# Per-expert gather, 22 weight slots and an earlier router in a two-block transformer kernel

## The edit

- Ranking: after each round of eight, the eight values are replaced (before, not after the last round), and the chosen are those that hold the replacement value. The threshold, the count and the scan over ties go away, in the router and in the attention of block one.
- `merge`: the logits of both token tiles are made here, with the router's weights as the stationary operand in four column groups, and a small product that adds the groups. The squares, root and table load for the second tile are here too. The shift's part of the logits is summed by VectorE first. One more pair of tiles (slots 16, 17) is issued once the gates have been used.
- Ring: 22 slots in place of 20; `router` issues four pairs.
- The gather of all experts at once, with its split of the tokens into two parts, goes away; each expert's 32 tokens are gathered in `expert`, those of expert e+1 within the down-projection of expert e. VectorE's loop over experts is unrolled.

```diff
-def rank_round(nc, ch, sc, wk, top, r, count):
+def rank_round(nc, ch, sc, wk, top, r):
     ch(nc.vector.max(top[:], src))
-    if r < count // 8 - 1:
-        ch(nc.vector.match_replace(out=wk, in_to_replace=top[:], in_values=src, imm_value=-3e38))
-def mark_ranked(nc, ch, sc, top, sel, cnt, count, ones):
...
+    ch(nc.vector.match_replace(out=wk, in_to_replace=top[:], in_values=src, imm_value=TAKEN))
...
 softmax_units, rank_keys:
                 if r == rounds - 1:
-                    mark_ranked(nc, ch, sc, top, sel[:, :, 0:nk], cnt, TOP_KEYS, g.ones[:, 0:nk])
-                    ch(v.tensor_scalar(keep[:, t, 0:nk], sel[:, 0, 0:nk], -1.0, -MASKED, ALU.add, ALU.mult))
+                    ch(v.tensor_scalar(keep[:, t, 0:nk], work[:, 0:nk], BELOW_ALL, MASKED, ALU.is_ge, ALU.mult))
...
-ER = 20
-EX_LATE = 18
+ER = 22
+FROM_GATES = 16
...
 merge_phase, sync:
             load_expert_pair(nc, g, sp, I, R + 2)
+            sp.wait_ge(S["mixed"], TT)
+            load_expert_pair(nc, g, sp, I, FROM_GATES)
...
 merge_phase, tensor:
-            for k in range(KC):
-                mm_(ps[:, 5, 0:NE], g.ones[:, 0:P], bent[:, k], start=k == 0, stop=k == KC - 1)
-            for k in range(KC):
-                mm_(ps[:, 4, 0:NE], xt[:, k, 0:P], g.router_w[:, k], start=k == 0, stop=k == KC - 1)
+            for t in range(TT):
+                pe.wait_ge(S["x"], t + 1)
+                turn_router(nc, g, t).then_inc(S["rt_turned"], 1)
+                if t == 0:
+                    pe.wait_ge(S["router_bent"], 4)
+                    mm_(ps[:, 5, 0:NE], g.ones[:, 0:P], shifted[:], start=True, stop=True)
+                pe.wait_ge(S["rt_xt"], 2 * t + 2)
+                for j in range(2):
+                    for c in range(4):
+                        mm = mm_(ps[32 * c:32 * c + 32, 4, P * t:P * t + P], g.router_w[:, 4 * j + c], xt[:, 4 * j + c, P * t:P * t + P],
+                                 start=j == 0, stop=j == 1)
+                mm.then_inc(S["rt_sums"], 1)
+                pe.wait_ge(S["rt_partial"], t + 1)
+                mm_(ps[:, 5, NE * t + NE:NE * t + 2 * NE], partial[:, t], by_group[:], start=True, stop=True)
...
 router_phase, sync:
-            load_first_late(nc, g, sp, I, 1)
-            for n in range(R, EX_LATE, 2):
-                if n > R + 6:
+            for n in range(R + 8, ER, 2):
+                if n != FROM_GATES:
                     load_expert_pair(nc, g, sp, I, n)
...
 expert_phase, tensor:
+            def gather(e):
+                pe.wait_ge(S["pick"], e + 1)
+                for t in range(TT):
+                    for q in range(4):
+                        mm = mm_(ps[32 * q:32 * q + 32, 6, 0:T], pick[:, t], g.x[:, t, T * q:T * q + T],
+                                 start=t == 0, stop=t == TT - 1)
+                mm.then_inc(S["gathered"], 1)
+            def turn_gathered(e):
+                pe.wait_ge(S["rows"], e + 1)
+                for h in range(2):
+                    mm = nc.tensor.transpose(ps[:, 6, T + P * h:T + P * h + P], rows[:].rearrange("s (p h) -> s h p", h=2)[:, h, :],
+                                             g.ident[:])
+                mm.then_inc(S["xturn"], 1)
...
+                    if e < NE - 1 and k == 1:
+                        gather(e + 1)
+                    if e < NE - 1 and k == 3:
+                        turn_gathered(e + 1)
...
 expert_phase, vector:
+            def picked(e):
+                for t in range(TT):
+                    ins = v.tensor_scalar(pick[:, t], iota[:], mt[:, t, e:e + 1], g.ss[:, 6 + t:7 + t], ALU.is_equal, ALU.mult)
+                ins.then_inc(S["pick"], 1)
+            def take_rows(e):
+                dve.wait_ge(S["gathered"], e + 1)
+                v.tensor_copy(rows[:], ps[:, 6, 0:T]).then_inc(S["rows"], 1)
+            def take_turned(e):
+                dve.wait_ge(S["xturn"], e + 1)
+                src = ps[:, 6, T:2 * T].rearrange("p (h q s) -> p h q s", h=2, q=4)
+                ch(v.tensor_tensor(xe[:], src, by_features(g.scale), ALU.mult))
+                v.tensor_tensor(xe[:], xe[:], by_features(g.shift), ALU.add).then_inc(S["xe"], 1)
```

More of the change, by code:

```diff
@@ L1125, in _ @@
                     ins.then_inc(S["added"], 1)
-def rank_round(nc, ch, sc, wk, top, r, count):
+TAKEN, BELOW_ALL = -3e38, -1e38
+def rank_round(nc, ch, sc, wk, top, r):
     src = sc if r == 0 else wk
     ch(nc.vector.max(top[:], src))
-    if r < count // 8 - 1:
-        ch(nc.vector.match_replace(out=wk, in_to_replace=top[:], in_values=src, imm_value=-3e38))
-def mark_ranked(nc, ch, sc, top, sel, cnt, count, ones):
[L1139 to L1156, removed]
+    ch(nc.vector.match_replace(out=wk, in_to_replace=top[:], in_values=src, imm_value=TAKEN))
 def softmax_units(nc, g, pr, qt, score, keep, gates):
@@ L1171, in softmax_units @@
         ps, o = g.ps, g.o
-        top, cnt = sb("top", [P, 8]), sb("cnt", [P, 4])
-        work, sel = pr[:, 0, T:2 * T], pr[:, 0, 2 * T:5 * T].rearrange("p (k n) -> p k n", k=3)
+        top, work = sb("top", [P, 8]), pr[:, 0, T:2 * T]
         steps = [(u, h0 + h, t) for u in "ab" for h0 in (0, 2) for t in range(TT) for h in range(2)]
@@ L1798 @@
 TPE = 3 * KC
-ER = 20
-EX_LATE = 18
-ROUTER_XT = 185280
-ROUTER_W = 178688
-EX_LATE_BASE = 229344 - 2 * 4 * WT
+ER = 22
+ROUTER_XT = 229344 - 4 * KC * T
+FROM_GATES = 16
 CTX0 = 4
@@ L3214, in merge_phase @@
         gates = sb("gates", [P, TT, 2 * D])
+        sb("up_to_slot", [P, (g.ex_base + 4 * WT * (FROM_GATES + 2 - R) - nc.sbuf_base) // 4])
         hsel = sb("hsel", [P, 2])
@@ L3223, in merge_phase @@
         rw, bent = sb("router_w", [P, KC, NE]), sb("router_w_shift", [P, KC, NE])
+        shifted, by_group = sb("router_shifted", [P, NE]), sb("router_groups", [P, NE])
+        partial = slg[:].rearrange("p (t n) -> p t n", t=TT)
         xt = g.router_xt
@@ L3255, in _ @@
                     sp.dma_start(late[:, n], row.rearrange("(k p) -> p k", p=P), allow_slow_non_contiguous=True).then_inc(S["late"], 16)
+            sp.dma_start(by_group[:], I["k_router_groups"]).then_inc(S["router_w"], 16)
             sp.dma_start(rw[:].rearrange("p (j h) e -> p j (h e)", h=2), I["router_w_2"][0].rearrange("(j p h) e -> p j (h e)", p=P, h=2)
@@ L3413, in _ @@
                 nc.scalar.copy(*router_half(g, 0, half)).then_inc(S["rt_xt"], 1)
-            nc.scalar.activation(tmp[:, 0], g.x[:, 0], ACT.Square, accum_out=g.ss[:, 0:1])
+            nc.scalar.activation(tmp[:, 0], g.x[:, 0], ACT.Square, accum_out=g.ss[:, 0:1]).then_inc(S["rt_squares"], 1)
+            act.wait_ge(S["rt_sums"], 1)
+            nc.scalar.copy(partial[:, 0], ps[:, 4, 0:P]).then_inc(S["rt_partial"], 1)
+            act.wait_ge(S["x"], 2)
+            nc.scalar.activation(tmp[:, 1], g.x[:, 1], ACT.Square, accum_out=g.ss[:, 1:2]).then_inc(S["rt_squares"], 1)
+            act.wait_ge(S["rt_mean"], 1)
+            nc.scalar.activation(g.ss[:, 4:6], g.ss[:, 2:4], ACT.Sqrt).then_inc(S["rt_root"], 1)
+            act.wait_ge(S["rt_turned"], 2)
+            nc.scalar.copy(*router_half(g, 1, 1)).then_inc(S["rt_xt"], 1)
+            nc.scalar.activation(ss[:, 6:7], g.ones[:, 0:1], ACT.Exp)
         @block.vector
@@ L3436, in _ @@
             ch.sync()
-            dve.wait_ge(S["router_w"], 16)
-            for dst, by in ((g.router_w, g.scale), (bent, g.shift)):
-                v.tensor_tensor(dst[:], rw[:], by[:, 2, :].unsqueeze(2).to_broadcast([P, KC, NE]), ALU.mult).then_inc(S["router_bent"], 1)
+            dve.wait_ge(S["router_w"], 32)
+            v.memset(g.router_w[:, :, NE:2 * NE], 0.0).then_inc(S["router_bent"], 1)
+            for dst, by in ((g.router_w[:, :, 0:NE], g.scale), (bent[:], g.shift)):
+                v.tensor_tensor(dst, rw[:], by[:, 2, :].unsqueeze(2).to_broadcast([P, KC, NE]), ALU.mult).then_inc(S["router_bent"], 1)
+            dve.wait_ge(S["router_bent"], 3)
+            v.tensor_reduce(shifted[:], bent[:].rearrange("p k e -> p e k"), AX_X, ALU.add).then_inc(S["router_bent"], 1)
             for j, name in enumerate(("norm1_post_2", "norm2_post_2")):
@@ L3516, in _ @@
                 v.tensor_tensor(g.x[:, t], g.x[:, t], tmp[:, t], ALU.add).then_inc(S["x"], 1)
+            dve.wait_ge(S["rt_squares"], TT)
+            v.tensor_scalar(g.ss[:, 2:4], g.ss[:, 0:2], 1.0 / D, EPS, ALU.mult, ALU.add).then_inc(S["rt_mean"], 1)
+            dve.wait_ge(S["rt_turned"], 2)
+            v.tensor_copy(*router_half(g, 1, 0)).then_inc(S["rt_xt"], 1)
+            dve.wait_ge(S["rt_root"], 1)
+            ch(v.reciprocal(g.ss[:, 6:8], g.ss[:, 4:6]))
+            dve.wait_ge(S["rt_sums"], 2)
+            v.tensor_copy(partial[:, 1], ps[:, 4, P:2 * P]).then_inc(S["rt_partial"], 1)
 def expert_slots(g, i, n):
@@ L3522, in expert_slots @@
         return g.ring[:, i:i + n, :].rearrange("p s n -> p (s n)")
-    if i < EX_LATE:
-        return g.ex_ring[:, i - R:i - R + n, :].rearrange("p s n -> p (s n)")
```

(118 more changed lines are left out.)

13 lines of the change are left out of this document (3 added, 10 removed).

## The program it belongs to

```python
def expert_choice_moe(h, p):
    affinity = jax.nn.softmax((h @ p['router_w']), axis=-1)
    gates, idx = lax.top_k(jnp.swapaxes(affinity, 1, 2), cap)          # cap = 32
    xe = jax.vmap(lambda hb, ib: hb[ib])(h, idx)
    hid = jax.nn.silu(jnp.einsum('becd,edf->becf', xe, p['exp_w1'])) * jnp.einsum('becd,edf->becf', xe, p['exp_w3'])
    ye = jnp.einsum('becf,efd->becd', hid, p['exp_w2']) * gates[..., None]
    return scatter_add(idx, ye)

h2 = rmsnorm(x, p['norm2_pre']) * (1.0 + m_lat[4]) + m_lat[3]
x = x + m_lat[5] * rmsnorm(expert_choice_moe(h2, p), p['norm2_post'])
```

## The kernel as it stood

| What | Value |
|---|---|
| Time, median of 3 (lowest to highest) | 2240.58 us (2240.55 to 2244.16) |
| Profiled execution, its span | 2238.1 us |
| TensorE busy (matmuls) | 1728.9 us, 77% |
| VectorE busy | 829.7 us, 37% |
| ScalarE busy | 649.7 us, 29% |
| Expert weights on the chain that ended last | 37% of the span |
| DMA in the 16 slices before the last one of 40 | 427 to 429 GB/s each |

### Profiler output for the unedited kernel

One profiled execution on the slowest core, in us unless ns is written; L12 is line 12 of the kernel. 1 busy time (PEld: TensorE's weight loads), 2 busy tenths in 40 slices (PEclk: granted clock), 3 DMA queues, 4 the chain that ended last, 5 costly groups with the idle time before them and its releaser, 6 DMA issues. The chain is left out here.

```text
span 2238.1 us, 36239 instructions
## 1 busy us (share of the span) xinstructions
PE 1728.9 (77%) x15830; PEld 1164.7 (52%) x15830; DVE 829.7 (37%) x1204; ACT 649.7 (29%) x1045; POOL 226.0 (10%) x222
## 2 busy tenths in 40 slices
PE   8999988979999978897889975655656566655554
PEld 8998986867878856886678741111111111111111
DVE  6654445766755666776556430000000000000001
ACT  5434445564324355434453310000000000000001
POOL 0100013430221122002420000000000000000000
PEclk9999998999999989898989988888787878788888
DMA  8554642236846522352216579999999999999997
GB/s 254 184 193 146 206 150 75 87 127 196 282 152 208 178 82 78 100 170 82 78 42 231 207 286 429 427 428 428 428 428 428 427 429 427 428 428 427 428 427 305
DMA packets 181905, 588.37 MB, mean 263 GB/s; under 512 B 11363, under 2 KB 144166, under 8 KB 156918
## 3 DMA queue, kind: packets, MB, share of 16 engines
q1 hardware_dynamic: 180550, 585.32, 67.8%
q10 hardware_dynamic: 1200, 0.76, 0.1%
HBM read 584.88 MB, written 1.17 MB: 262 GB/s over the span
## 5 line engine op out<-in xcount | busy, mean ns | idle before, releaser
L193 DVE TENSOR_TENSOR split_lo<-ring,split_hi 128x2048 fp32r<-128x2048 f32 (+1 forms) x126 | 293.5, 2332 | 191.8 <-ACT split_hi L186 191.0
L3743 PE MATMUL ps<-ex_ring,ex_xe 128*32 128x512 f32 x1440 | 223.2, 753 | 164.4 <-DMA ex_ring<-in_exp_w 164.4
L3824 DVE TENSOR_TENSOR ex_hid<-ps,ex_silu 128x512 f32<-128x512 f32 x16 | 11.1, 692 | 863.1 <-PE ps L3743 863.1
L222 PE MATMUL ps<-xt_hi,split_hi 128*128 128x256 f32 x984 | 283.6, 288 | 11.2 <-DVE xt_lo L351 5.2
L186 ACT CAST split_hi<-ring 128x2048 fp32r<-128x2048 f32 (+1 forms) x126 | 238.5, 1896 | 145.8 <-PE ps L224 125.3
L223 PE MATMUL ps<-xt_lo,split_hi 128*128 128x256 f32 x984 | 278.5, 283 | 0.0
L224 PE MATMUL ps<-xt_hi,split_lo 128*128 128x256 f32 x984 | 278.2, 283 | 0.0
L3743 PEld LDWEIGHTS ps<-ex_ring,ex_xe 128*32 128x32 f32 x1440 | 44.1, 124 | 337.6 <-DMA ex_ring<-in_exp_w 248.9
L222 PEld LDWEIGHTS ps<-xt_hi,split_hi 128*128 128x128 f32 x984 | 187.5, 191 | 23.2 <-issue 14.5
L222 PE MATMUL ps<-split_hi,xt_hi 128*128 128x256 f32 (+1 forms) x560 | 175.7, 314 | 16.7 <-DVE split_lo L193 7.0
L223 PEld LDWEIGHTS ps<-xt_lo,split_hi 128*128 128x128 f32 x984 | 187.7, 191 | 1.2 <-issue 1.2
(11 more groups left out here) (776 smaller groups left out, 2778.5 us busy)
## 6 DMA issues: line engine op xcount, KB each, us to landing
ex_ring<-in_exp_w SPq DMA_DIRECT2D x133, 2048.0 KB, 46.1
ring<-in_exp_w SPq DMA_DIRECT2D x39, 2048.0 KB, 45.7
ring<-in_w_in SPq DMA_DIRECT2D x55, 1024.0 KB, 5.3
ex_late<-in_exp_w SPq DMA_DIRECT2D x18, 2048.0 KB, 46.9
ring<-in_ffn_w_gate SPq DMA_DIRECT2D x22, 1024.0 KB, 6.1
ring<-in_ffn_w_up SPq DMA_DIRECT2D x22, 1024.0 KB, 5.5
ring<-in_ffn_w_down SPq DMA_DIRECT2D x22, 1024.0 KB, 4.9
ring<-in_mod_w SPq DMA_DIRECT2D x16, 1024.0 KB, 6.2
```

Of the source, the lines that this page charges most:

```text
L193: eng.tensor_tensor(g.wlo[:, s % H, 0:n], g.ring[:, i % R, 0:n], g.whi[:, s % H, 0:n].bitcast(F32), ALU.subtract).then_inc(g.tiles_split, 1)
L222: nc.tensor.matmul(out, lhs[0], rhs[0], start=start, stop=False, skip_group_check=shared)
L3743: mm = mm_(ps[32 * q:32 * q + 32, 4 + u, :], xe[:, k], w[:, 512 * q:512 * q + 512], start=k == 0, stop=k == KC - 1)
L3824: v.tensor_tensor(hid[:], ps[:, 5, :], silu[:], ALU.mult).then_inc(S["hid"], 1)
```

## Measured

Change in run time: -0.94%.

The changed kernel took 2219.78 us, the median of 4 runs (2215.77 to 2224.07), beside 2241.07 us (2240.55 to 2244.16) for the kernel before. The ratio is 0.9906 with a 95% interval of 0.9889 to 0.9923. The profiled execution of after has a span of 2216.0 us, 22.1 us less than that of before.

The account below looks back on a forecast made before the run. The prediction took the kernel, where the change acts, to be bound by the stream of expert weights at 428 GB/s. Its sum was 2240.6 - 18.4 (stream) - 3 (block one) = 2219 us, with a range of 2213 to 2226 us.

Parts of the forecast that it names:

- What bounds the stretch: From the router phase through the experts: the stream of expert weights bounds, at 428 GB/s or 2.45 us a tile.
- The gain from the stream: Router to experts: the stream starts 30.7 us earlier, less 5 tiles or 12.3 us, which gives 18.4 us.
- The router's chain: Router phase: logits some 5 us earlier, then 8 us to `mt` (12.8 before) and 4.5 us to the experts (12.4 before).
- The cover: Start of experts: first expert near 1303 us, the router's eight tiles occupy DMA until about 1311 us, so no gap.
- The gather per expert: Experts: perhaps 3 us more of TensorE per expert, within some 24 us free of 59 us of DMA, costing nothing.
- The strongest rival of the forecast: Expert stream: instruction fetches and TensorE's reads slow it to 415 GB/s, kernel 2247 us; chance of slower 0.02.
- Block one: Attention of block one: TensorE waits 3.8 us for VectorE behind the marking of keys; 3 us of it should go.
- The main term: Router to experts: the earlier start of the weight stream, less the tiles still to come, gives 18.4 us.

## Review

### Why the prediction was right

The main cause of the 21.3 us (2241.07 to 2219.78 us) is that the stream of expert weights no longer stops between the router and the experts, and starts with two more tiles already in. Before, DMA moved nothing from 1310 to 1320 us; after, 413 GB/s. When the router's ranking was done four times over in the changed kernel, the stop came back (a DMA share of 0.11 over 10 us), and TensorE's products with the last weights, which wait for the last load, came 9.2 to 9.6 us later for 11.7 us of delay.

- **What bounds the stretch.** The forecast was a stream of 428 GB/s at 2.45 us a tile, with the start of the stream as the thing to move. That held: 428 GB/s before, after, and with 20 slots. The Trainium skill, page "DMA: Bandwidth & Descriptors", section "Where 436 GB/s comes from", puts the ceiling of the fabric at 435 GB/s, and this trace, with 428 GB/s, agrees. The same section has loads from HBM bound by the memory's side at about 358 GB/s per core; this kernel's one core exceeds that with 428 GB/s, and the measurement decides.
- **The gain from the stream.** The forecast was 18.4 us; from the router's first load to the last product the kernel went from 936.6 to 918.6 us, 18.0 us. Putting the extra pair back into the router phase delayed the last weights by 5.1 to 5.6 us (4.9 us by bytes), so the remaining 12.4 to 13.1 us are the rest of DMA that went away; in the kernel before it moved 1 GB/s over the 13 us from 1308 to 1321 us. Going back to 20 slots made the stretch 2.1 to 2.5 us longer, by a rest that came back.
- **The router's chain.** The forecast was logits 5 us sooner, 8 us from them to `mt`, and 4.5 us on to the first expert. Measured from the router's first load: 6.05 us sooner, 8.85 us and 5.5 us. The first expert began 14.4 us after the router's first load, against 13 us in the forecast. The way from logits to `mt` had taken 12.8 us. Of the 4.0 us that it lost, up to 1.8 us are not the count that went away: beside GpSimd the first marking instruction had taken 2.10 us, and in the changed kernel, where GpSimd does nothing there, one of that size takes 0.28 us. No run puts the common gather back alone; its part, 12.4 us from `mt` to the experts before and 5.5 us after, is read from the two traces.
- **The cover.** The forecast saw the first expert at 1303 us and DMA busy until 1311 us, which looks like 8 us to spare. What must come in time is the first load into a freed slot: it was issued 17.7 us after the router's first, since the first expert's first two tiles took 3.3 us (1299.47 to 1302.73 us), and its data move about 1 us later. With the ranking done four times, 11.7 us of delay put the last weights 9.2 to 9.6 us later, so 2.1 to 2.5 us were to spare. The conclusion "no gap" held, but the forecast compared the wrong moment with the end of the queued loads: a first expert 3 us later still would have brought the gap back.
- **The gather per expert.** The forecast was 3 us of TensorE per expert at no cost. The products of the gather took 13.0 us for seven experts in a stretch of 400 us, 1.9 us each, of the 58.8 us that the load of an expert takes (24 tiles of 2.45 us), and the stream didn't slow down. The strongest rival of the forecast, a stream slowed to 415 GB/s by instruction fetches and reads, didn't occur.
- **Block one.** The forecast was 3 us out of a wait of 3.8 us. The wait fell to 0.3 us. With the counted marking of keys alone put back, the attention stretch took 5.6 us more and the kernel 3.6 us more. The local term was about twice the forecast one; 2.3 us of it were gone by 760 us in that pair of runs, for a cause that is open. The net agrees with the 3 us, though its uncertainty is as large as itself: the intervals of the two ratios overlap.
- **What the sum left out.** The merge phase grew by 1.2 us, from its load of `rw_ln_g` to the router's first load (98.4 to 99.6 us), as it now makes the second tile's logits. The router phase still began 4.3 us earlier in the profile, but its start differs by up to 6.7 us between kernels that are alike up to there (1285.03, 1287.92 and 1291.75 us), so the profiles can't show what the changes ahead of it gave. The medians leave 3.3 us (21.3 less 18.0) for all that lies outside the stretch of 18.0 us.

The sum of 2219 us was met by 2219.78 us (2218.52 us when the same kernel was run again). The main term, 18.4 us, is borne out by its parts. That the rest of the sum fits to within 1 us is partly luck: the extra 1.2 us in the merge and the net of block one are small against the main term and not known to 1 us.

### What to carry to other kernels

Where a stream of weights bounds the end, look for the one place where it stops and count two things: the tiles that are in before it, and the time until the first slot is free again, plus the way of a load to its first bytes. A shorter chain pays in full until the queued transfers cover it, and nothing after that (here they covered 2.1 to 2.5 us); a load moved into a stretch where DMA rests pays its whole transfer at once. Deeper buffers pay only at such a stop: two more slots were worth 2.3 us and changed nothing in the steady stream.

### What the runs showed of the hardware

A short instruction of VectorE was slow beside GpSimd and ended just behind it. In the kernel before, VectorE's first marking instruction on 16x256 elements took 2.10 us, and it ended at 1304.00 us:

```profile
1301.90 2.10 DVE L1143 TENSOR_SCALAR rt_sel<-rt_at,rt_top 16x256 f32<-16x256 f32 x1
```

```profile
1299.20 4.65 POOL L3643 TENSOR_TENSOR rt_xn_lo<-xet,rt_xn_hi 128x1024 fp32r<-128x1024 f32 x2 [7.05 <-ACT rt_xn_hi L3636]
```

GpSimd's pair of subtractions ended at 1303.85 us. With the new marking alone, another `TENSOR_SCALAR` of the same size took 1.60 us and ended at 1302.21 us, again 0.15 us after GpSimd (1302.06 us). In the changed kernel, where GpSimd does nothing there, it took 0.28 us. `MAX8` and `MATCH_REPLACE8` on the same data, beside GpSimd, took the same 0.42 and 0.40 us with and without it. The Trainium skill, page "SBUF — State Buffer", section "SBUF: two separate sides", says that VectorE, in its two-port modes or with two inputs from SBUF, and GpSimd share one pair of ports as an exclusive lock for a whole instruction, and that the one that comes second blocks; the ends 0.15 us apart in both kernels agree with this.

TensorE began the experts of the changed kernel at the lower of its two clocks: the granted clock was 0.50, that is 1.2 GHz, from 1290 to 1300 us, after it had been busy for 3.4 of the 10 us ahead of it. The first two tiles of the first expert took 3.3 us, where the kernel before, which came out of its common gather with a granted clock of 1.00 from 1320 us on, took 2.0 us (1321.09 to 1323.07 us). So 1.3 us of the shorter chain went back to the clock. They cost nothing at the end, as the queued loads covered them, but they narrowed the cover. At the very end the last product took 1.99 us in some executions and 3.79 us in others, in kernels whose work there is the same. The granted clock was 1.00 in the one case, here the changed kernel run again, and 0.50 in the other, here the one with the ranking done four times:

```profile
2206.00:2208.00 2.00, 1.93 (x8) 0.69 (x8) 0.00 (x0) 0.77 (x2) 0.00 (x0) 1.00 0.00 0
```

```profile
2220.00:2224.00 4.00, 3.62 (x8) 1.19 (x8) 0.15 (x1) 1.53 (x4) 0.00 (x0) 0.50 0.00 0
```
